# A hybrid recurrence and differential-attention layer on Trainium2: one exponential for the scores of two attention steps

## The chip, the cores and the metric

The kernel runs on all 8 cores of one Trainium2 chip, one batch row of the input on each core. The cores do the same work on different data and exchange nothing. Time is device microseconds (us) of the slowest core. The engines of a core are TensorE (PE, matmuls and transposes; PEld is its weight load), ScalarE (ACT), VectorE (DVE), GpSimd (POOL) and SyncE (SP, which only issues transfers here). Scores and sums are made in PSUM, which the kernel uses as 8 banks of 512 fp32 columns on 128 partitions.

## The reference, cut to what matters

```python
def diff_attention(q, k, v, rel_bias, lam):      # q,k (B,S,H,2,64), v (B,S,H,128)
    ...
        s1 = jnp.einsum("bhqd,bhkd->bhqk", q1i, k1) * scale + bias
        s2 = jnp.einsum("bhqd,bhkd->bhqk", q2i, k2) * scale + bias
        p1 = jax.nn.softmax(jnp.where(mask, s1, NEG_INF), axis=-1)
        p2 = jax.nn.softmax(jnp.where(mask, s2, NEG_INF), axis=-1)
        p = (p1 - lam * p2).astype(vt.dtype)
        return jnp.einsum("bhqk,bhkv->bhqv", p, vt)

def reference(x, ...):                            # x (8, 4096, 1024)
        h = rms_norm(x, norm_gain[l])
        z = jnp.einsum("bsd,de->bse", h, w_in[l])          # 1024 -> 6144
        ...
        y_lru = rg_lru(causal_depthwise_conv(x_lru, ...), ...) * jax.nn.silu(g_lru)
        q = rms_norm(zq, q_norm_gain[l])
        k = rms_norm(zk, k_norm_gain[l])
        att = rms_norm(diff_attention(q, k, zv, rel_bias, lam), subln_gain[l]) * (1.0 - lam_init)
        y_att = att.reshape(bsz, s, ATT_WIDTH) * jax.nn.silu(g_att)
        x = x + jnp.einsum("bse,ed->bsd", jnp.concatenate([y_lru, y_att], axis=-1), w_out[l])
```

Eight heads, 4096 positions, causal. Each head has two softmaxes, called components here; both use the same values. The relative-position bias differs from a constant only near the diagonal.

## The kernel before, in words

Three stages follow one another. The first (to about 520 us) transposes the input into `xT` and computes the recurrence, unit by unit. The last (from about 2045 us) is the output projection. Between them lie the heads, where the change is.

**Tiles.** A head's 4096 positions are 16 chunks of 256. A step is one chunk of queries `qc` against one chunk of keys `ks`; a head has NST = 136 of them, all heads NG = 1088. `CHUNKS` takes the query chunks as 15, 0, 14, 1, 13, 2 and so on, and a chunk has `qc + 1` steps: first the diagonal one (`ks == qc`), then `ks = qc - 1`, then the others. Only the first two of a chunk are biased: DVE multiplies their exponentials by a table of factors (`factor`, L801).

**Slots.** The heads run in slots, one step in each. TensorE handles two slots at a time (`tensor_heads`), in this order: `scores` of both steps (L525, eight matmuls of 256 columns, four for each step), then whichever `weighted_sum` calls the table `PV_AT` places in the two slots (L546, eight matmuls of 129 columns for each), then the filling: pieces of the next head's projections (`projection_piece`, L493, eight matmuls of 256 columns for two slots), and now and then transposes (L504, L511). The scores of head 0 start at slot 136, so that the first 136 slots are projections alone, and the last head's 136 slots have no projections.

**The table of weighted sums.** `weighted_sums` lets a chunk's first sum come at least three slots after the last sum of the chunk ahead, and lets at most two sums stand in a slot. So a pair of slots holds none, one, two, three or four sums. TensorE's order is that of the program, and the change does not touch it.

**Banks and their waits.** Step g writes its scores into the banks `b = (g % 2) * 2` and `b + 1`: banks 0 and 1 for an even step, 2 and 3 for an odd one. Banks 4 and 5 hold the sums, 6 and 7 what fills. Before it writes, `scores` waits for the exponential of the step two before:

```python
        if g >= 2:
            pe.wait_ge(s_exp, g - 1)
```

ScalarE (`scalar_heads`) takes the exponential of step g (L676), 1024 columns from two banks to `pt[g % 8]` in bf16, or 2 times 384 where the step is diagonal; it waits for `s_qk`, which counts steps whose scores are done, and it adds one to `s_exp`. Once in eight slots each it also squares a projection (`zsq`, L682) and takes a tanh (`tg`, L687), both in odd slots behind the exponential. `weighted_sum` waits for `s_exp`, and for `s_fac` where the step is biased. DVE works down one list, `DVE_ORDER`, in which a `factor` waits for `s_exp` too, and everything behind it in the list waits with it.

The eight buffers `pt` let the sums lag behind the exponentials. Between scores and exponentials there are just the four banks.

Of the kernel before, what the change touches and what calls it, by code (L numbers as in the profile page):

```python
# [8 lines left out]
BF16 = mybir.dt.bfloat16  # L9
AF = mybir.ActivationFunctionType  # L10
# [92 lines left out]
NG = 8 * NST  # L103
ORDER = [15, 14] + list(range(14))
PIDX = {p: i for i, p in enumerate(ORDER)}
NPT, NAC, NOT, NYN, NYA = 8, 2, 3, 4, 3
# [3 lines left out]
def step(g):  # L110
    h, i = divmod(g, NST)
    return (h,) + STEPS[i]


def biased(g):
    _, qc, ks = step(g)
    return ks >= qc - 1
# [2 lines left out]
FAC_BEFORE = [0]  # L120
for _g in range(NG):
    FAC_BEFORE.append(FAC_BEFORE[-1] + (1 if biased(_g) else 0))


def weighted_sums():
# [123 lines left out]
def build():  # L249
# [20 lines left out]
    ps = nc.alloc_psum_tensor("ps", [128, 8, 512], F32)  # L270
    psb = {b: ps[:, b, :].bitcast(BF16) for b in (6, 7)}
    sb = Arena(nc)
# [31 lines left out]
    sb = Arena(nc, pre)  # L304
# [6 lines left out]
    sb = Arena(nc, xa_at)  # L311
    hk8 = sb("hk8", [128, 8, 256], F32)

    sb = Arena(nc, stage)
# [1 line left out]
    Vb = [sb("Vb%d" % i, [128, 32, 130], BF16) for i in range(2)]  # L316
    sg = [sb("sg%d" % i, [128, 32, 128], BF16) for i in range(2)]
    wh = [wh0, sb("wh1", [128, 8, 512], BF16)]
    pt = [sb("pt%d" % i, [128, 2, 512], BF16) for i in range(NPT)]
    zsq = [sb("zsq%d" % i, [128, 512], F32) for i in range(2)]  # L320
    zg = [sb("zg%d" % i, [128, 512], F32) for i in range(2)]
    zst = [sb("zst%d" % i, [128, 16], F32) for i in range(2)]
# [9 lines left out]
    sb = Arena(nc, stage)  # L332
    xres = [sb("xres%d" % i, [128, D], F32) for i in range(2)]
    ores = [sb("ores%d" % i, [128, D], F32) for i in range(2)]
    sb = Arena(nc, xT_at)
# [26 lines left out]
    s_qk, s_exp, s_fac, s_pv = (sem(n) for n in ("s_qk", "s_exp", "s_fac", "s_pv"))  # L362
# [225 lines left out]
    def scalar_engine(act):  # L588
        act.wait_ge(s_lprod, 1)
        act.activation(out=small[:, SM_LS + 2:SM_LS + 4], in_=small[:, SM_LS:SM_LS + 2], func=AF.Exp).then_inc(s_lexp, 1)  # L590
        act.wait_ge(d_const, 96)
        act.activation(out=small[:, SM_T0:SM_T0 + 8], in_=cvec[:, CV_LL:CV_LL + 8], func=AF.Exp, scale=-1.0).then_inc(s_act, 1)
        act.wait_ge(s_act, 1)
        act.activation(out=small[:, SM_T0 + 8:SM_T0 + 16], in_=small[:, SM_T0:SM_T0 + 8], func=AF.Ln, bias=1.0).then_inc(s_lexp, 1)
        scalar_recurrence(act)
        scalar_heads(act)
        for tb in range(32):
            act.wait_ge(s_ores, 2 * tb + 2)
            act.dma_start(out=out_d[tb * 128:(tb + 1) * 128, :], in_=ores[tb % 2][:]).then_inc(d_ores[tb % 2], 16)
        for i in range(2):  # L600
            act.wait_ge(d_ores[i], 16 * 16)
# [64 lines left out]
    def scalar_heads(act):  # L666
        for s_ in range(NSLOT):
            g = s_ - NST
            if 0 <= g < NG:
                h, qc, ks = step(g)  # L670
                w = 384 if ks == qc else 512
                b = (g % 2) * 2
                if g >= NPT:
                    act.wait_ge(s_pv, g - NPT + 1)
                act.wait_ge(s_qk, g + 1)
                act.activation(out=pt[g % NPT][:, :, 0:w], in_=ps[:, b:b + 2, 0:w], func=AF.Exp).then_inc(s_exp, 1)  # L676
            for kind, n in ACT_AT.get(s_, []):
                if kind == "zs":
                    act.wait_ge(s_pA, n + 1)
                    if n >= 2:  # L680
                        act.wait_ge(s_red, n - 1)
                    act.activation(out=zsq[n % 2][:], in_=ps[:, 6, :], func=AF.Square).then_inc(s_zs, 1)  # L682
                else:
                    act.wait_ge(s_pB, n + 1)
                    if n >= 2:
                        act.wait_ge(s_sg, n - 1)
                    act.activation(out=tg_[n % 2][:], in_=ps[:, 7, :].rearrange("p (t x) -> p t x", t=2)[:, :, 128:256], func=AF.Tanh, scale=0.5).then_inc(s_th, 1)  # L687
# [477 lines left out]
```

## Time and profile before

| | |
|---|---|
| median of 3 runs | 2274.6 us (2273.04 to 2274.79) |
| the profiled execution: its own time | 2294.68 us |
| its span on the slowest core, core 5 | 2292.9 us |
| spans of the eight cores | 2257.1 to 2292.9 us |
| mean granted TensorE clock of the cores | 0.941 (core 5) to 0.966 |
| busy share on core 5 | PE 89%, ACT 64%, DVE 54%, POOL 26% |
| exponentials L676, count and mean | 1088, 1003 ns |

The profile is one execution, seen on its slowest core. A granted clock of 1 is 2.4 GHz and 0.5 is 1.2 GHz, and a mean between them says how a stretch was divided; core 5 also shows 0.81 in one stretch. In the timelines, a row merges like instructions that follow one another: start, length of the whole row, engine, line, operation, tiles, count, and in brackets the idle time ahead of it and who ended it. A matmul's end is modelled and overlaps the start of the next, so the step from one row's start to another's is the number to go by.

### The profile page before, as it was taken

The numbers are of one execution on the slowest core, as the hardware profiler recorded it, in microseconds if no ns is written. First come the engines' busy times: TensorE is split into PE (matmuls) and PEld (weight loads), VectorE is DVE, ScalarE is ACT, GpSimd is POOL, SyncE is SP. The second block draws the span as 40 slices with busy tenths as digits, with TensorE's granted clock in tenths as the row PEclk, the third lists the DMA queues.
The fourth block names the chain that finished last, engine by engine and source line by source line (L and its number), as shares of the span: only waits on it lengthen the run. The fifth ranks groups of instructions, "written<-read, shape, count | busy, mean of one in ns | idle before, by whom it ended". The sixth has DMA issues, their size and how long they took to land.

```text
span 2292.9 us, 63307 instructions; the slowest of 8 cores (2257.1 to 2292.9 us)
## 1 busy us (share of the span) xinstructions
PE 2034.3 (89%) x20370; PEld 1383.3 (60%) x20370; DVE 1240.6 (54%) x3115; ACT 1466.1 (64%) x1813; POOL 596.7 (26%) x991
## 2 busy tenths in 40 slices
PE   5778888958899999999999999999999987759999
PEld 3443333327677777777777777777777765534444
DVE  4667777765455555556556555556656553431211
ACT  3767777751566787777777777777777777750000
POOL 5532112113322323323323332333323321210000
PEclk9889998768888999999999999999999999989999
DMA  8323212020200200200020020020000003116664
GB/s 174 118 77 50 41 31 40 21 37 7 20 8 8 26 7 9 26 7 9 8 25 9 8 25 9 8 27 8 8 8 8 8 18 72 36 65 209 223 231 171
DMA packets 112417, 108.90 MB, mean 47 GB/s; under 512 B 55107, under 2 KB 97516, under 8 KB 112108
## 3 DMA queue, kind: packets, MB, share of 16 engines
q1 hardware_dynamic: 56252, 72.87, 10.5%
q0 software_dynamic: 51248, 15.21, 6.8%
q10 hardware_dynamic: 4608, 16.78, 1.8%
q8 instruction: 185, 3.03, 0.5%
q14 instruction: 124, 1.02, 0.2%
HBM read 86.47 MB, written 33.57 MB: 52 GB/s over the span
## 4 chain that ended last, share of the span: by engine, by line
PE 69%; issue 11%; DVE 9%; ACT 7%; DMA 3%; POOL 1%; DVEq 1%; ACTq 0%; SPq 0%; POOLq 0%
PE ps L546 22%; PE ps L493 15%; PE ps L525 10%; PE ps L582 9%; PE ps L430 7%; ACT pt L676 4%; PE ps L475 2%; DMA mixc<-mixscr 2%; PE ps L424 1%; DVE accs L855 1%; PE ps L504 1%; DVE hh L779 1%; DVE gg L753 1%; ACT L633 1%; DVE ot L867 1%
## 5 line engine op out<-in xcount | busy, mean ns | idle before, releaser
L676 ACT ACTIVATE pt<-ps 128x1024 bf16<-128x1024 f32 (+1 forms) x1088 | 1024.3, 1003 | 279.8 <-PE ps L525 272.7
L546 PE MATMUL ps<-Vb,pt 128*128 128x129 bf16 x8448 | 587.6, 225 | 30.1 <-DVE pt L801 17.3
L546 PEld LDWEIGHTS ps<-Vb,pt 128*128 128x128 bf16 x8448 | 507.2, 100 | 135.0 <-issue 133.5
L493 PE MATMUL ps<-wh,xT 128*128 128x256 bf16 x4096 | 542.9, 279 | 38.4 <-DVE qk L831 18.8
L493 PEld LDWEIGHTS ps<-wh,xT 128*128 128x128 bf16 x4096 | 385.6, 100 | 103.8 <-issue 59.2
L525 PE MATMUL ps<-qk 64*128 64x256 bf16 (+1 forms) x4352 | 361.3, 273 | 68.6 <-ACT pt L676 66.8
L525 PEld LDWEIGHTS ps<-qk 64*128 64x128 bf16 x4352 | 158.6, 95 | 207.6 <-issue 165.9
L430 PE MATMUL ps<-xT,wl 128*128 128x512 bf16 x1024 | 258.7, 408 | 4.0 <-DVE gg L753 2.7
L582 PE MATMUL ps<-wo,mixc 128*128 128x512 bf16 x1024 | 222.8, 381 | 14.5 <-DMA mixc<-mixscr 14.5
L987 POOL TENSOR_TENSOR zst<-zst,mh 128x8 f32<-128x8 f32 x128 | 213.9, 1671 | 27.2 <-POOL zst L983 26.9
L430 PEld LDWEIGHTS ps<-xT,wl 128*128 128x128 bf16 x1024 | 106.3, 104 | 143.5 <-issue 62.8
L582 PEld LDWEIGHTS ps<-wo,mixc 128*128 128x128 bf16 x1024 | 100.2, 98 | 136.9 <-issue 18.0
L831 DVE COPY qk<-ps 128x512 bf16<-128x512 bf16 x128 | 54.1, 423 | 217.5 <-PE ps L504 216.9
L983 POOL TENSOR_SCALAR zst<-zst 128x8 f32<-128x8 f32 x128 | 26.3, 206 | 483.9 <-DVE zst L815 483.9
L727 DVE TENSOR_TENSOR ores<-ps,xres 128x512 f32<-128x512 f32 x64 | 44.2, 691 | 193.4 <-PE ps L582 193.4
L855 DVE COPY accs<-ps 128x516 f32<-128x516 f32 x128 | 88.3, 690 | 90.9 <-PE ps L546 89.8
L886 DVE SCALAR_TENSOR_TENSOR yn<-ot,tl,sg 128x128 bf16<-128x128 f32 x256 | 83.6, 368 | 96.1 <-POOL tl L999 93.4
L682 ACT ACTIVATE zsq<-ps 128x512 f32<-128x512 f32 x128 | 76.9, 601 | 89.4 <-PE ps L493 74.4
L960 POOL TENSOR_SCALAR w<-w 128x512 f32<-128x512 f32 x64 | 53.4, 835 | 301.2 <-ACT w L642 301.2
L992 POOL TENSOR_TENSOR tl<-accs 128x2 f32<-128x2 f32 x128 | 29.1, 227 | 372.2 <-DVE accs L855 372.2
L801 DVE TENSOR_TENSOR pt<-pt,eb 128x768 bf16<-128x768 bf16 (+1 forms) x248 | 97.7, 423 | 26.0 <-ACT pt L676 25.8
L808 DVE TENSOR_TENSOR zg<-ps,gain 128x512 f32<-128x512 f32 x128 | 88.2, 689 | 40.4 <-ACT zsq L682 39.5
(87 smaller groups left out, 2004.9 us busy)
## 6 DMA issues: line engine op xcount, KB each, us to landing
xa<-x SPq DMA_DIRECT2D x32, 512.0 KB, 3.8
mixc<-mixscr SPq DMA_DIRECT2D x8, 2048.0 KB, 11.6
xres<-x SPq DMA_DIRECT2D x32, 512.0 KB, 5.4
out<-ores ACTq DMA_DIRECT2D x32, 512.0 KB, 5.4
mixscr<-ylb SPq DMA_DIRECT2D x64, 128.0 KB, 1.8
wh<-w_in POOLq DMA_DIRECT2D x32, 256.0 KB, 7.9
mixscr<-yat SPq DMA_DIRECT2D x128, 64.0 KB, 1.6
wl<-w_in POOLq DMA_DIRECT2D x16, 256.0 KB, 6.8
```

Of the source, the lines that this page charges most:

```text
L430: m = pe.matmul(ps[:, bank, :], w[:, k, :], xT[:, k, tc * 512:(tc + 1) * 512], start=(k == 0), stop=(k == 7))
L493: m = pe.matmul(ps[:, bank, t * 256:(t + 1) * 256], xT[:, k, (2 * p + t) * 128:(2 * p + t + 1) * 128], wh[h % 2][:, k, w0:w0 + 256], start ...
L525: m = pe.matmul(ps[:, b + c, kbl * 256:kbl * 256 + w], qk[h % 2][64 * c:64 * c + 64, 1, (2 * ks + kbl) * 128:(2 * ks + kbl + 1) * 128], qk ...
L546: m = pe.matmul(ps[:, 4 + j, c * 129:c * 129 + 129], p_[:, c, o:o + 128], Vb[h % 2][:, 2 * ks + kbl, 0:129], start=(first and kbl == 0 and ...
L582: m = pe.matmul(ps[:, n % 8, :], mixc[tc % 2][:, e, j * 128:(j + 1) * 128], wo[:, e, half * 512:(half + 1) * 512], start=(e == 0), stop=(e ...
L676: act.activation(out=pt[g % NPT][:, :, 0:w], in_=ps[:, b:b + 2, 0:w], func=AF.Exp).then_inc(s_exp, 1)
L682: act.activation(out=zsq[n % 2][:], in_=ps[:, 6, :], func=AF.Square).then_inc(s_zs, 1)
L801: v.tensor_tensor(out=p_[:, :, lo:lo + w], in0=p_[:, :, lo:lo + w], in1=eb[:, h, e0:e0 + w].unsqueeze(1).to_broadcast([128, 2, w]), op=ALU ...
L808: v.tensor_tensor(out=zg[n % 2][:].rearrange("p (t x) -> p t x", t=2), in0=ps[:, 6, :].rearrange("p (t x) -> p t x", t=2), in1=gain[:].uns ...
L855: v.tensor_copy(out=accs[m % NAC][:], in_=ps[:, 4:6, 0:258]).then_inc(s_acc, 1)
L886: v.scalar_tensor_tensor(out=yn[m % NYN][:, j, :], in0=ot[m % NOT][:, j, :], scalar=tl[m % NYN][:, 10 + j:11 + j], in1=sg[h % 2][:, 2 * qc ...
L987: g.tensor_tensor(out=z[:, 8:16], in0=z[:, 0:8], in1=mh8[:], op=ALU.pow).then_inc(s_zr, 1)
```

## The change

A pair of slots (steps g0 even and g0 + 1) is whole where neither step is diagonal. There the exponential of the even step is dropped, and the odd step's place takes one exponential over banks 0 to 3, 2048 columns, which adds 2 to `s_exp`. The eight `pt` buffers become one tensor so that two neighbours can be written together; their places in memory stay. Pairs with a diagonal step keep two exponentials. 424 of the 544 pairs are whole, so 848 exponentials become 424. No wait of TensorE, DVE or GpSimd changes in the code.

```diff
+def whole_pair(g):
+
+    g0 = g - g % 2
+    return all(step(k)[1] != step(k)[2] for k in (g0, g0 + 1))
...
-    pt = [sb("pt%d" % i, [128, 2, 512], BF16) for i in range(NPT)]
+    ptall = sb("pt", [128, NPT, 2, 512], BF16)
+    pt = [ptall[:, i, :, :] for i in range(NPT)]
...
     def scalar_heads(act):
         for s_ in range(NSLOT):
             g = s_ - NST
-            if 0 <= g < NG:
+            if 0 <= g < NG and whole_pair(g):
+                if g % 2:
+                    if g >= NPT:
+                        act.wait_ge(s_pv, g - NPT + 1)
+                    act.wait_ge(s_qk, g + 1)
+                    act.activation(out=ptall[:, g % NPT - 1:g % NPT + 1, :, :], in_=ps[:, 0:4, :], func=AF.Exp).then_inc(s_exp, 2)
+            elif 0 <= g < NG:
```

ScalarE's own queue at the start of the first head's attention, before (`pt0` is the diagonal step of chunk 15, `pt1` its second; `zsq` and `tg` are the projections' square and tanh):

```order
L676 ACTIVATE pt0_86<-ps 128x2x384 [waits s_qk]
L676 ACTIVATE pt1_87<-ps 128x1024 [waits s_qk]
L676 ACTIVATE pt2_88<-ps 128x1024 [waits s_qk]
L676 ACTIVATE pt3_89<-ps 128x1024 [waits s_qk]
L682 ACTIVATE zsq0_94<-ps 128x512 [waits s_pA,s_red]
L676 ACTIVATE pt4_90<-ps 128x1024 [waits s_qk]
L676 ACTIVATE pt5_91<-ps 128x1024 [waits s_qk]
L676 ACTIVATE pt6_92<-ps 128x1024 [waits s_qk]
L676 ACTIVATE pt7_93<-ps 128x1024 [waits s_qk]
L687 ACTIVATE tg0_102<-ps 128x256 [waits s_pB,s_sg]
```

and the same place now (lines are those of the changed kernel; a row that ends in x2 stands for two in a row):

```order
L689 ACTIVATE pt_86<-ps 128x2x384 [waits s_qk]
L689 ACTIVATE pt_86<-ps 128x1024 [waits s_qk]
L681 ACTIVATE pt_86<-ps 128x2048 [waits s_qk]
L695 ACTIVATE zsq0_87<-ps 128x512 [waits s_pA,s_red]
L681 ACTIVATE pt_86<-ps 128x2048 [waits s_qk] x2
L700 ACTIVATE tg0_95<-ps 128x256 [waits s_pB,s_sg]
```

Two exponentials of a whole pair have become one at the place of the second; the square and the tanh keep their places behind it.

TensorE's queue in the same stretch, which is the same before and now (before's lines):

```order
L525 MATMUL ps<-qk0_79 128x256 [waits s_tev,s_exp]
L525 MATMUL ps<-qk0_79 128x256 x3
L525 MATMUL ps<-qk0_79 128x256 [waits s_tev,s_exp]
L525 MATMUL ps<-qk0_79 128x256 x3
L546 MATMUL ps<-Vb0_81,pt2_88 128x129 [waits s_exp,s_vc]
L546 MATMUL ps<-Vb0_81,pt2_88 128x129 x7
L546 MATMUL ps<-Vb0_81,pt3_89 128x129 [waits s_exp,s_vc]
L546 MATMUL ps<-Vb0_81,pt3_89 128x129 x7
L493 MATMUL ps<-wh1_85,xT_43 128x256 [waits d_wh1,s_vc,s_sg]
L493 MATMUL ps<-wh1_85,xT_43 128x256 x7
```

The waits on `s_exp` ahead of a pair's scores stand where they stood; what has moved is the moment at which ScalarE raises `s_exp` for the even step.

## Rows read from the trace of the kernel before

**Rows 1.** The page: span, busy times, chain of waits by engine.
```profile
span 2292.9 us, 63307 instructions; the slowest of 8 cores (2257.1 to 2292.9 us)
PE 2034.3 (89%) x20370; PEld 1383.3 (60%) x20370; DVE 1240.6 (54%) x3115; ACT 1466.1 (64%) x1813; POOL 596.7 (26%) x991
PE 69%; issue 11%; DVE 9%; ACT 7%; DMA 3%; POOL 1%; DVEq 1%; ACTq 0%; SPq 0%; POOLq 0%
```

**Rows 2.** Busy time by stretch: heads 0, 1, 5, 7; then two short stretches.
```profile
core 5: us, PE busy (x) PEld busy (x) DVE busy (x) ACT busy (x) POOL busy (x), PEclk, DMA share, GB/s
592.00:790.00 198.00, 192.09 (x2189) 146.72 (x2188) 102.49 (x306) 140.75 (x168) 56.75 (x99) 0.83 0.13 17
790.00:974.00 184.00, 172.75 (x2217) 135.57 (x2216) 105.18 (x319) 140.98 (x169) 56.79 (x100) 0.98 0.10 15
...
1522.00:1703.00 181.00, 169.31 (x2212) 133.02 (x2208) 105.46 (x319) 140.48 (x169) 53.11 (x96) 1.00 0.04 9
...
1886.00:2043.00 157.00, 125.05 (x1629) 88.61 (x1627) 63.63 (x224) 124.67 (x136) 32.14 (x72) 0.93 0.19 45
...
1905.00:1912.00 7.00, 3.96 (x50) 2.29 (x50) 3.81 (x15) 6.47 (x9) 2.42 (x5) 1.00 0.00 0
1912.10:1918.90 6.80, 6.08 (x55) 5.37 (x56) 3.36 (x11) 2.56 (x3) 2.45 (x6) 0.50 0.76 114
```

**Rows 3.** The page's group of the exponentials, with ScalarE's idle time before them.
```profile
L676 ACT ACTIVATE pt<-ps 128x1024 bf16<-128x1024 f32 (+1 forms) x1088 | 1024.3, 1003 | 279.8 <-PE ps L525 272.7
```

**Rows 4.** Timeline of TensorE, six pairs of slots in head 4.
```profile
1460.06 0.61 PE L525 MATMUL ps<-qk 64*128 64x256 bf16 x8
...
1463.06 0.61 PE L525 MATMUL ps<-qk 64*128 64x256 bf16 x8
...
1465.50 0.64 PE L525 MATMUL ps<-qk 64*128 64x256 bf16 x8
...
1468.19 0.56 PE L525 MATMUL ps<-qk 64*128 64x256 bf16 x8
...
1470.57 0.61 PE L525 MATMUL ps<-qk 64*128 64x256 bf16 x8
1471.12 1.05 PE L493 MATMUL ps<-wh,xT 128*128 128x256 bf16 x8
...
1472.24 0.39 PE L525 MATMUL ps<-qk 64*128 64x256 bf16 x4
1473.15 0.40 PE L525 MATMUL ps<-qk 64*128 64x256 bf16 x4 [0.52 <-ACT pt L676]
1473.59 1.88 PE L546 MATMUL ps<-Vb,pt 128*128 128x129 bf16 x30
...
1476.28 0.56 PE L525 MATMUL ps<-qk 64*128 64x256 bf16 x8
```

**Rows 5.** Timeline of ScalarE in the same stretch.
```profile
1471.07 1.94 ACT L676 ACTIVATE pt<-ps 128x1024 bf16<-128x1024 f32 x2 [0.71 <-PE ps L525]
1472.89 0.61 ACT L682 ACTIVATE zsq<-ps 128x512 f32<-128x512 f32 x1
1473.37 1.96 ACT L676 ACTIVATE pt<-ps 128x1024 bf16<-128x1024 f32 x2
```

**Rows 6.** ScalarE's groups by form: busy, mean ns of one.
```profile
L676 ACT ACTIVATE pt<-ps 128x1024 bf16<-128x1024 f32 x960 | 934.1, 1028 | 252.2 <-PE ps L525 248.8
L682 ACT ACTIVATE zsq<-ps 128x512 f32<-128x512 f32 x128 | 76.9, 601 | 89.4 <-PE ps L493 74.4 <-DMA mixscr<-ylb 14.8
```

**Rows 7.** TensorE's waits, heads 0 to 6 (592 to 1886 us).
```profile
PE ps L525 <- ACT pt L676: 41.4, 96, 0.6
PE ps L546 <- DVE pt L801: 16.3, 33, 1.2
PE ps L493 <- DVE qk L831: 9.3, 7, 1.4
PE ps L546 <- DVE accs L855: 2.7, 9, 0.6
```

**Rows 8.** The same, last head (1886 to 2043 us).
```profile
PE ps L525 <- ACT pt L676: 25.4, 48, 1.1
```

**Rows 9.** VectorE's factors in heads 2 to 6 (974 to 1886 us).
```profile
L801 DVE TENSOR_TENSOR pt<-pt,eb 128x768 bf16<-128x768 bf16 (+1 forms) x155 | 60.6, 423 | 15.5 <-ACT pt L676 15.3 <-issue 0.2
```

**Rows 10.** Scores in the last head at half clock, timeline of TensorE.
```profile
1914.43 1.03 PE L525 MATMUL ps<-qk 64*128 64x256 bf16 x8
```

## The prediction

> **What bounds the kernel now.** I read the page first. TensorE is busy for 89% of the span and holds 69% of the chain of waits; ScalarE is busy for 64% and holds 7% of the chain [rows 1]. The page's group of the exponentials then shows which of the two waits for the other: ScalarE stood idle 272.7 us for TensorE's scores [rows 3], while TensorE stood idle for exponentials only 41.4 us in heads 0 to 6 and 25.4 us in the last head [rows 7, 8]. So ScalarE has room nearly everywhere. The busy times by stretch say the same: a head takes 181 to 184 us for its 68 pairs of slots, about 2.7 us each, with TensorE busy 94% and ScalarE 77% of it; the last head, without projections, takes 157 us, or 2.3 us a pair, with both near 80% [rows 2]. Shortening ScalarE's work is therefore worth little. What matters is when scores may start.
>
> The timelines show that. TensorE's pairs differ in length with the number of weighted sums that the table puts in them. From scores to scores, the pair with three sums takes 3.00 us, two pairs with two sums take 2.44 and 2.69 (the second has a transpose), the pair with none takes 1.67, and the pair with four takes 4.04, of which 0.52 is a wait for ScalarE [rows 4]. ScalarE takes two exponentials in 1.94 us [rows 5]. The 1.67 us pair is possible only because the four banks work as two halves: while ScalarE reads banks 2 and 3, TensorE already writes 0 and 1. Scores started at 1472.24, in the middle of the exponentials of 1471.07 to 1473.01, and the second half at 1473.15, 0.14 us after those ended [rows 4, 5].
>
> **The change part by part.** *Removed and added:* 848 exponentials go and 424 come. From 128x512 to 128x1024 an ACTIVATE grows from 601 to 1028 ns [rows 6], so 0.834 ns a column and 174 ns besides. For 2048 columns that is 1.88 us. Two take 1.94 us, so each pair saves ScalarE 0.06 us, 25 us in all, on an engine that others rarely wait for: worth 0 by itself. What covers it is TensorE's own work; where that cover is gone the saving is already in the chain below.
>
> *Moved:* the wait. Scores of an even step used to need the exponential of the even step before, which ended about 1 us ahead of its neighbour. Now both banks' halves come free together. And the exponential starts only when both steps' scores are there. So behind a whole pair nothing overlaps any more between scores and exponential:
> 0.61 (eight score matmuls) + 0.11 (the first exponential started 0.50 after scores that take 0.39 for one step: 1470.57 to 1471.07) + 1.88 + 0.14 = **2.74 us** [rows 4 to 6].
> No whole pair can be shorter. TensorE's sums and projections lie beside the 1.88 us; a pair whose own work is under 2.74 us is stretched to it, and a longer one keeps its length and loses any wait for ScalarE that it has. Queued behind the scores' wait on TensorE are that pair's sums and projections, hence everybody.
>
> *Heads 0 to 6.* By the table of sums, their 371 whole pairs hold 69 with no sum, 21 with one, 184 with two, 35 with three and 62 with four. None: 69 x (2.74 - 1.67) = 74. One: halfway between 1.67 and 2.44, so 21 x 0.69 = 14. Two: 0.30 and 0.05 by turns, 184 x 0.175 = 32. Three and four: nothing. Together 120. Against it, TensorE's 41.4 us of waits for exponentials [rows 7] stand in long pairs that follow short ones (the 0.52 of rows 4), and go: -41. Its waits for DVE (16.3 + 9.3 + 2.7 = 28 us) partly disappear in the new idle time; I take half, -14. That leaves +65. A check on the six pairs of rows 4: they took 16.22 us and would take 3.00 + 2.74 + 2.74 + 2.38 (mixed, unchanged) + 2.74 + 3.52 = 17.12; 0.90 for six pairs is 71 us for 476.
>
> *Last head.* Own work without projections is below 2.74 in nearly every pair, so 53 whole pairs x 2.74 = 145; the 15 mixed ones have exponentials of 1.03 and 0.81 and the same two latencies, some 2.2 us each, 33; and a few four-sum pairs wait for DVE, 2. That is 180 against 157: +23.
>
> *The square and tanh* (0.6 and 0.4 us) follow the pair's exponential, start when the projections are done, that is about when the next scores start, and fit beside those 0.72 us: nothing. If the projection comes late, the exponential behind it does; bounded by 128 x 0.3 = 38 us, and I take 0, since a pair with projections pending is a long one.
>
> *Factors.* In 32 whole pairs the even step is biased. Its factor now starts about 1 us later, and DVE's list stands still behind it. A factor takes 0.42 us [rows 9] and the sum that needs it comes three slots on, so TensorE doesn't wait; what stands behind it can. Bounds 0 and 32 x 1 = 32 us; I take 0, since DVE is busy only 58% here [rows 2].
>
> *The clock.* Idle TensorE lowers the granted clock: in the last head it averages 0.93, that is 14% of the time at the 1.2 GHz level, and after seven microseconds with TensorE 57% busy 6.8 us at that level followed, after which it came back to 2.4 GHz [rows 2]. Scores take 1.03 us there instead of 0.61 [rows 10], so a pair on the 2.74 chain grows by 0.42. In the last head, pairs with up to two sums will have TensorE busy for 22 to 51% of 2.74 us. If half of that head runs at 1.2 GHz, 33 pairs less the 8 of now, +10. In heads 0 to 6 the pairs without sums sink to 57%, and I add 2. Together +12.
>
> **Sum:** 65 + 23 + 12 = +100 us. The profiled execution took 2294.7 us; core 5 had granted 0.83 in head 0, which took 198 us there against 184 in head 1 [rows 2], so that run is 20 us over the median of 2274.6. The sum is 2395 against that execution, and against the median **2375 us**.
>
> The unknown is the wide exponential, which nothing before shows. Above: no saving at all, 2 x 1.028 = 2.06 us, chain 2.91, +0.17 in some 325 short pairs, +55. Below: 0.834 x 2048 = 1.71 without any fixed part, chain 2.57, about -36. I take 1.88, as both form rows lie on one line.
>
> **The rivals.**
> *The clock sinks throughout* (10%). For it: every pair without sums now has a long idle stretch. Against it: a half clock itself fills TensorE's time and brought the full clock back each time. If in heads 0 to 6 a fifth of the time ran at 1.2 GHz, some 100 pairs, their own work (2.5 us) would exceed the chain by up to 2 us or add 0.42: about +65, and **2440 us**. The Trainium skill (TensorE: Matmul & The Clock Gate, Loop structure matters more than you think) says that whether matmuls stay warm follows from the loop nest, and here waiting moves inside the loop; by it this rival gains weight, the sum above stays.
> *The chain is shorter than reckoned* (5%), because TensorE catches up in long pairs what it lost in short ones: only the last head and the pairs without sums pay, about **2315 us**. Against it: a bank's wait can't be made up later.
> *Nothing happens* (2%): the serial chain lies inside TensorE's own work. That needs 2.44 us pairs to be the shortest; rows 4 show 1.67. **2275 us**.
> *Faster* (3%): ScalarE's 25 us are saved and the 66.8 us of waits for it shrink by as much, **2255 us**. It decides from the point where the four-bank exponential is under 2.44 - 0.86 = 1.58 us, 0.69 ns a column plus fixed part, in two-sum pairs; the form rows give 0.83. The Trainium skill (ScalarE: Activation LUTs, Rules for kernel authors) budgets about 0.3 us for each ACTIVATE besides its elements, by which 424 fewer would save 127 us of ScalarE, on an engine with 270 us of idle time. The row's 0.06 us a pair speaks against that size.
>
> **How the numbers follow.** The chain theory has 80%, with the predicted time. The rest of the rivals have 20% as given. The range of 2335 to 2430 takes in both bounds of the wide exponential and the unpriced factors and squares; outside lie nothing, faster, the shorter chain and most of the clock rival. About 0.2% (4.5 us) is what a measurement of this kernel can tell from no change. Slower 0.95, same 0.02, faster 0.03.
>
> **What would show it.** Right: 424 exponentials of 128x2048 at 1.85 to 1.92 us; scores of pairs without sums 2.7 to 2.8 us apart; TensorE's waits for exponentials rising from 67 us to over 250; ScalarE's idle time before exponentials rising too; heads of 190 to 194 us and a last head of 180 to 195. Wrong: pairs at 1.67 us still there, a wide exponential over 2 us, or a mean granted clock under 0.9 in heads 1 to 6.

## The result and the profile after

The changed kernel is slower by 4.3%: the ratio of its runs to those of the kernel before is 1.043, with a 95% interval of 1.0409 to 1.0452. On 2274.7 us that is +98 us, or 2372 us; +100 and 2375 were predicted. The slowest core of the profiled execution spans 2369.0 us. The median over all four of its runs, 2423 us, includes two in which one die was disturbed, and is not used here. A second set of runs gave 1.0417 (1.0393 to 1.0442).

The page of the changed kernel, whose lines answer to [rows 1, 3]:

```profile
span 2369.0 us, 61984 instructions; the slowest of 8 cores (2353.6 to 2369.0 us)
PE 2011.8 (85%) x20316; PEld 1372.2 (58%) x20370; DVE 1242.5 (52%) x3115; ACT 1457.5 (62%) x1389; POOL 598.8 (25%) x991
PE 59%; ACT 19%; issue 9%; DVE 7%; DMA 3%; POOL 1%; DVEq 1%; ACTq 0%; SPq 0%; POOLq 0%
L681 ACT ACTIVATE pt<-ps 128x2048 bf16<-128x2048 f32 x424 | 795.9, 1877 | 347.8 <-PE ps L532 345.2
```

No engine has noticeably more to do, and yet the span grew. (TensorE's busy time is lower by 22 us mainly because the core shown before had a granted clock of 0.83 in head 0 [rows 2], and the core shown here 1.00.) ScalarE's share of the chain went from 7% to 19%, while its idle time for TensorE's scores rose as well: the wide exponential alone waits 345 us for scores. Together with TensorE's longer waits for the exponential, shown below, that is what a serial chain looks like. The wide exponential takes 1877 ns; 1.88 us was reckoned.

The timeline of TensorE for the same six pairs of slots in head 4 as in [rows 4]:

```profile
1474.80 0.61 PE L532 MATMUL ps<-qk 64*128 64x256 bf16 x8
...
1477.81 0.61 PE L532 MATMUL ps<-qk 64*128 64x256 bf16 x8
...
1480.54 0.62 PE L532 MATMUL ps<-qk 64*128 64x256 bf16 x8 [0.23 <-ACT pt L681]
...
1483.29 0.63 PE L532 MATMUL ps<-qk 64*128 64x256 bf16 x8
...
1485.74 0.61 PE L532 MATMUL ps<-qk 64*128 64x256 bf16 x8
1486.28 1.05 PE L500 MATMUL ps<-wh,xT 128*128 128x256 bf16 x8
...
1488.47 0.63 PE L532 MATMUL ps<-qk 64*128 64x256 bf16 x8 [1.03 <-ACT pt L681]
1489.15 2.04 PE L553 MATMUL ps<-Vb,pt 128*128 128x129 bf16 x30
...
1491.99 0.28 PE L532 MATMUL ps<-qk 64*128 64x256 bf16 x2
```

and ScalarE's, whose columns are those of [rows 5]:

```profile
1486.45 1.88 ACT L681 ACTIVATE pt<-ps 128x2048 bf16<-128x2048 f32 x1 [1.00 <-PE ps L532]
1488.23 0.59 ACT L695 ACTIVATE zsq<-ps 128x512 f32<-128x512 f32 x1
1489.20 1.88 ACT L681 ACTIVATE pt<-ps 128x2048 bf16<-128x2048 f32 x1 [0.38 <-PE ps L532]
```

From scores to scores the six pairs take 3.01, 2.73, 2.75, 2.45, 2.73 and 3.52 us, 17.19 in all; before it was 16.22, and 17.12 was predicted for them. The pair without sums is the plainest. Its scores start at 1485.74, the exponential 0.71 us later, when both steps are done; it ends at 1488.33, and the next scores start 0.14 us after that. TensorE had run out of work at about 1487.4 and stood idle for 1.03 us. The four-sum pair behind it lost its wait of 0.52 us and went from 4.04 to 3.52.

### The profile page after: what moved, and what is told of

Same layout as the page of the kernel before. It is cut to its first block, busy times and chain, and to the rows that moved or that the text cites. A ratio compares the mean times of both kernels' runs of the same rounds, so it can differ in the third digit from the quotient of the medians.

```text
span 2369.0 us, 61984 instructions; the slowest of 8 cores (2353.6 to 2369.0 us)
## 1 busy us (share of the span) xinstructions
PE 2011.8 (85%) x20316; PEld 1372.2 (58%) x20370; DVE 1242.5 (52%) x3115; ACT 1457.5 (62%) x1389; POOL 598.8 (25%) x991
## 4 chain that ended last, share of the span: by engine, by line
PE 59%; ACT 19%; issue 9%; DVE 7%; DMA 3%; POOL 1%; DVEq 1%; ACTq 0%; SPq 0%; POOLq 0%
PE ps L553 17%; ACT pt L681 16%; PE ps L532 12%; PE ps L500 11%; PE ps L589 8%; PE ps L437 6%; DMA mixc<-mixscr 2%; PE ps L482 2%; PE ps L431 1%; DVE hh L792 1%; DVE gg L766 1%; PE ps L511 1%; DVE accs L868 1%; ACT pt L689 1%; PE ps L468 1%
## 5 line engine op out<-in xcount | busy, mean ns | idle before, releaser
L681 ACT ACTIVATE pt<-ps 128x2048 bf16<-128x2048 f32 x424 | 795.9, 1877 | 347.8 <-PE ps L532 345.2
L500 PE MATMUL ps<-wh,xT 128*128 128x256 bf16 x4096 | 530.6, 275 | 39.4 <-DVE qk L844 19.6
L532 PE MATMUL ps<-qk 64*128 64x256 bf16 (+1 forms) x4352 | 350.4, 272 | 169.9 <-ACT pt L681 154.7
L500 PEld LDWEIGHTS ps<-wh,xT 128*128 128x128 bf16 x4096 | 379.6, 98 | 100.5 <-issue 60.5
L437 PE MATMUL ps<-xT,wl 128*128 128x512 bf16 x1001 | 248.0, 398 | 5.8 <-DVE gg L766 2.7
L689 ACT ACTIVATE pt<-ps 128x768 bf16<-128x768 f32 (+1 forms) x240 | 205.1, 907 | 54.7 <-PE ps L532 46.6
```

The costliest lines, as they stand in the source:

```text
L437: m = pe.matmul(ps[:, bank, :], w[:, k, :], xT[:, k, tc * 512:(tc + 1) * 512], start=(k == 0), stop=(k == 7))
L500: m = pe.matmul(ps[:, bank, t * 256:(t + 1) * 256], xT[:, k, (2 * p + t) * 128:(2 * p + t + 1) * 128], wh[h % 2][:, k, w0:w0 + 256], start ...
L532: m = pe.matmul(ps[:, b + c, kbl * 256:kbl * 256 + w], qk[h % 2][64 * c:64 * c + 64, 1, (2 * ks + kbl) * 128:(2 * ks + kbl + 1) * 128], qk ...
L681: act.activation(out=ptall[:, g % NPT - 1:g % NPT + 1, :, :], in_=ps[:, 0:4, :], func=AF.Exp).then_inc(s_exp, 2)
```

## The experiments

All were run on eight cores. What is called the heads' time is read from the traces: from the first score matmul of head 0 to the last of head 7, the median over the cores. It is 1427.9 us before and 1523.0 in the changed kernel: that is +95 us, so nearly the whole difference of the two kernels lies there. Likewise a "pair" is the time from one pair's first score matmul to the next pair's, over all cores.

**The change again**, as a yardstick.

> The change itself once more, as the yardstick beside the three edits. Chain theory (scores 0.61, latency 0.11, wide exponential 1.88, latency 0.14, one behind the other): 4.3% over the kernel before, some 2372 us. A theory of chance (the slower time belongs to the chip or the run): anywhere within 1% of the kernel before.

Ratio 1.0417 (1.0393 to 1.0442), +95 us. The slower time belongs to the kernel.

**Serial, but with two exponentials.** This takes the wide instruction away and keeps the chain.

```diff
-                    act.activation(out=ptall[:, g % NPT - 1:g % NPT + 1, :, :], in_=ps[:, 0:4, :], func=AF.Exp).then_inc(s_exp, 2)
+                    act.activation(out=pt[(g - 1) % NPT][:, :, :], in_=ps[:, 0:2, :], func=AF.Exp)
+                    act.activation(out=pt[g % NPT][:, :, :], in_=ps[:, 2:4, :], func=AF.Exp).then_inc(s_exp, 2)
```

> In a whole pair two exponentials of 1024 columns as before, but both behind the wait for both steps' scores, and the count raised only by the second, by 2. The wide instruction is gone, the serial chain is kept. Chain theory: 0.61 + 0.11 + 1.94 + 0.14 = 2.80 us for a pair, 0.06 longer than the change in some 320 short pairs, so 15 to 20 us over the change: 2385 to 2395 us. Rival (the wide four-bank read itself is what costs): back to within 10 us of the kernel before, 2265 to 2285 us.

Ratio 1.0539 (1.0503 to 1.0575): +123 us, 2397 us. In the timeline of TensorE, then ScalarE, for the pair without sums that stands at the same place:

```profile
1504.72 0.61 PE L532 MATMUL ps<-qk 64*128 64x256 bf16 x8
...
1507.51 0.79 PE L532 MATMUL ps<-qk 64*128 64x256 bf16 x8 [1.09 <-ACT pt L682]
```
```profile
1505.43 1.02 ACT L681 ACTIVATE pt<-ps 128x1024 bf16<-128x1024 f32 x1 [1.00 <-PE ps L532]
1506.35 1.02 ACT L682 ACTIVATE pt<-ps 128x1024 bf16<-128x1024 f32 x1
```

0.71 to the first exponential, 1.94 for both, 0.14 to the next scores: 2.79 us. The width of the instruction costs nothing; it saves something. Pairs without sums have a median of 2.80 us, as reckoned, against 2.73 in the change. The heads' time is 24 us over the change's, a little more than the 15 to 20 expected: four-sum pairs too grew, from a mean of 3.36 to 3.46 us, which the chain doesn't account for.

**Only the late release.** Each exponential starts as soon as its own scores are there; both report at the second's end.

```diff
-                if g % 2:
-                    ...
-                    act.activation(out=ptall[...], in_=ps[:, 0:4, :], func=AF.Exp).then_inc(s_exp, 2)
+                b = (g % 2) * 2
+                if g >= NPT:
+                    act.wait_ge(s_pv, g - NPT + 1)
+                act.wait_ge(s_qk, g + 1)
+                e_ = act.activation(out=pt[g % NPT][:, :, :], in_=ps[:, b:b + 2, :], func=AF.Exp)
+                if g % 2:
+                    e_.then_inc(s_exp, 2)
```

> In a whole pair two exponentials, each starting as soon as its own step's scores are there, as before; only the release is late: the count rises by 2 with the second. Chain theory: the start latency falls from 0.72 to 0.50 us and 1.88 becomes 1.94, so 2.58 us a pair: +45 to +65 us over the kernel before, 2320 to 2340 us. Rival (the late start is the whole cost, the release is hidden): within 10 us of the kernel before.

Ratio 1.0236 (1.021 to 1.0262): +54 us, 2328 us. In the timeline of TensorE, then ScalarE, for the same pair without sums:

```profile
1472.17 0.61 PE L532 MATMUL ps<-qk 64*128 64x256 bf16 x8
1472.71 1.05 PE L500 MATMUL ps<-wh,xT 128*128 128x256 bf16 x8
...
1474.75 0.78 PE L532 MATMUL ps<-qk 64*128 64x256 bf16 x8 [0.88 <-ACT pt L681]
```
```profile
1472.66 1.94 ACT L681 ACTIVATE pt<-ps 128x1024 bf16<-128x1024 f32 x2 [0.71 <-PE ps L532]
```

0.49 to the first exponential, 1.94 for both, 0.15 to the next scores: 2.58 us.

**Only the late start.** Both exponentials wait for both steps' scores, and each reports when it ends.

```diff
-                    act.activation(out=ptall[:, g % NPT - 1:g % NPT + 1, :, :], in_=ps[:, 0:4, :], func=AF.Exp).then_inc(s_exp, 2)
+                    act.activation(out=pt[(g - 1) % NPT][:, :, :], in_=ps[:, 0:2, :], func=AF.Exp).then_inc(s_exp, 1)
+                    act.activation(out=pt[g % NPT][:, :, :], in_=ps[:, 2:4, :], func=AF.Exp).then_inc(s_exp, 1)
```

> In a whole pair two exponentials, both behind the wait for both steps' scores, but each raises the count by 1 when it ends, so that banks 0 and 1 come free early. Chain theory: scores of the even step overlap the second exponential; what stays in series is the odd step's scores: 0.14 + 0.30 + 0.11 + 1.94 = about 2.5 us a pair: +30 to +50 us over the kernel before, 2305 to 2325 us. Rival (only the late release costs): within 10 us of the kernel before. Rival (start and release add up separately): the excess of this run and that of the late release together make that of the serial pair of exponentials.

Ratio 1.0208 (1.0168 to 1.0248): +47 us, 2322 us. The time is in the range, but not for the reason that was expected, a serial 2.5 us in each short pair. TensorE's timeline, then ScalarE's:

```profile
1459.91 0.61 PE L532 MATMUL ps<-qk 64*128 64x256 bf16 x8
1460.45 1.05 PE L500 MATMUL ps<-wh,xT 128*128 128x256 bf16 x8
...
1461.79 0.40 PE L532 MATMUL ps<-qk 64*128 64x256 bf16 x4 [0.18 <-ACT pt L681]
```
```profile
1460.62 1.02 ACT L681 ACTIVATE pt<-ps 128x1024 bf16<-128x1024 f32 x1 [0.93 <-PE ps L532]
1461.54 1.02 ACT L682 ACTIVATE pt<-ps 128x1024 bf16<-128x1024 f32 x1
```

The pair without sums takes 1.88 us to the next even scores, which start 0.15 us after the first exponential ends; the odd step's scores, and what stands behind them, wait for the second. The next pair pays for that: four-sum pairs keep their median of 4.04 us, where the change has 3.39. Only in the last head, where most pairs are short, do the pairs with two sums show the 2.5 us (median 2.57). Late start and late release add up to 101 us where both together cost 123. So neither alone is the cost, and some 22 us come only with both (24 in the heads' time).

**The last head alone.**

```diff
-    return all(step(k)[1] != step(k)[2] for k in (g0, g0 + 1))
+    return g0 >= 7 * NST and all(step(k)[1] != step(k)[2] for k in (g0, g0 + 1))
```

> The wide exponential only in the 53 whole pairs of the last head, which has no projections. Chain theory: +23 (the prediction's term) to +33 us (head 7 took 190 us in the profile of the changed kernel against 157): 2298 to 2308 us. Rival (the cost arises in heads 0 to 6 alone): within 5 us of the kernel before.

Ratio 1.0146 (1.0081 to 1.021), +33 us, at the upper end of the 23 to 33 expected. In the traces head 7 takes 187 us against 155, and the others are unchanged.

**By the number of sums in the pair.** Three kernels split the 424 wide exponentials by the table of weighted sums: those with three or four, none, and one or two. The diff is that of the first; the others have `sums == 0` and `sums in (1, 2)`.

```diff
-    return all(step(k)[1] != step(k)[2] for k in (g0, g0 + 1))
+    sums = sum(len(PV_AT.get(NST + k, [])) for k in (g0, g0 + 1))
+    return sums >= 3 and all(step(k)[1] != step(k)[2] for k in (g0, g0 + 1))
```

> The wide exponential only in the 111 whole pairs that hold three or four weighted sums, whose own TensorE work is over the 2.74 us of the chain. Chain theory: nothing waits, 0 to +6 us: 2270 to 2281 us; the 0.06 us a pair that ScalarE saves could give at most -6 us. Rival (every wide exponential costs the same, 98 us / 424 = 0.23 us): +26 us, 2300 us.

> The wide exponential only in the 79 whole pairs without a weighted sum, own work 1.67 us or less. Chain theory: each is stretched by 1.07 us or more (79 x 1.07 = 85 us), but the long pair behind it loses its waits for ScalarE (some 40 us): +30 to +55 us, 2305 to 2330 us. Rival (every wide exponential costs the same): 79 x 0.23 = +18 us, 2293 us.

> The wide exponential only in the 234 whole pairs with one or two weighted sums. Chain theory: each goes to 2.73 us and nothing is given back in long pairs, since these follow pairs without sums, which stay at 1.66 us: one sum 21 x 0.39 = 8, two sums 184 x 0.17 = 31, last head 28 x 0.65 = 18, together +55 to +65 us, 2330 to 2340 us, with the four-sum pairs still at 4.04 us. Rival (every wide exponential costs the same, 0.23 us): +54 us too, so the time does not tell these apart, the steps from scores to scores do: 0.23 us more in each pair of these kinds, however long it was. Rival (what is given back in long pairs comes from all short pairs alike): +35 to +45 us, and four-sum pairs shortened towards 3.4 us.

Of the last one only the profiled execution can be compared, 2344.8 us, so it has no ratio. The heads' time from the traces serves for all three:

| wide exponential in | count | ratio (interval) | heads' time, over before |
|---|---|---|---|
| pairs with 3 or 4 sums | 111 | 1.001 (0.9977 to 1.0042) | +4 us |
| pairs with no sum | 79 | 1.0083 (1.005 to 1.0115) | +22 us |
| pairs with 1 or 2 sums | 234 | none | +64 us |
| all whole pairs (the change) | 424 | 1.043 (1.0409 to 1.0452) | +95 us |

The first line tells the chain from an equal price: 111 wide exponentials cost nothing that can be measured in the runs where TensorE has over 2.74 us of its own work. A price of 0.23 us on each would have been +26 us, outside the interval. Of the +4 us in the traces, 3 lie in the last head (155.1 to 158.3 us), where five pairs with three sums, without projections, took 2.39 us and now 2.95. The three lines add up to 90 of the 95 us.

The pairs without sums cost 19 us in the runs, under the 30 to 55 expected, and their ratio alone would fit the rival of an equal price. TensorE's timeline says otherwise:

```profile
1465.54 0.61 PE L533 MATMUL ps<-qk 64*128 64x256 bf16 x8
1466.08 1.05 PE L501 MATMUL ps<-wh,xT 128*128 128x256 bf16 x8
...
1468.27 0.78 PE L533 MATMUL ps<-qk 64*128 64x256 bf16 x8 [1.03 <-ACT pt L682]
1469.09 1.88 PE L554 MATMUL ps<-Vb,pt 128*128 128x129 bf16 x30
...
1471.78 0.34 PE L533 MATMUL ps<-qk 64*128 64x256 bf16 x4
```

The pair goes from 1.67 to 2.73 us, and the four-sum pair behind it from 4.04 to 3.51. Over heads 0 to 6 the 69 pairs without sums cost 69 us (mean 1.82 to 2.82) and the 76 four-sum pairs, diagonal ones included, give back 46 (3.93 to 3.35 and 4.16 to 3.44); one-sum pairs give 6 more. I had counted on 40 us that come back; it was some 60, the last head included. With the wide form in one- and two-sum pairs instead, the pattern is turned round (TensorE's timeline again):

```profile
1471.59 0.61 PE L533 MATMUL ps<-qk 64*128 64x256 bf16 x8
...
1474.33 0.63 PE L533 MATMUL ps<-qk 64*128 64x256 bf16 x8 [0.23 <-ACT pt L682]
...
1479.53 0.61 PE L533 MATMUL ps<-qk 64*128 64x256 bf16 x8
...
1481.19 0.39 PE L533 MATMUL ps<-qk 64*128 64x256 bf16 x4
1482.10 0.40 PE L533 MATMUL ps<-qk 64*128 64x256 bf16 x4 [0.52 <-ACT pt L690]
```

The heads' time grew by 64 us, within the 55 to 65 expected. A two-sum pair takes 2.74 us, the pair without sums 1.66 as before, and the four-sum pair still waits its 0.52 us. So what is given back comes only behind pairs without sums.

**More work to hold the clock.** The changed kernel, with matmuls added in the last head whose result nobody reads:

```diff
             for s_ in (s0, s0 + 1):
                 for g in PV_AT.get(s_, []):
                     weighted_sum(pe, g)
+            if s0 - NST >= 7 * NST + 8 and s0 - NST < NG and sum(len(PV_AT.get(s_, [])) for s_ in (s0, s0 + 1)) <= 2:
+                pe.wait_ge(s_tev, 128)
+                for kbl in range(8):
+                    pe.matmul(ps[:, 6, 0:256], qk[1][:, 1, kbl * 128:(kbl + 1) * 128], qk[1][:, 0, 0:256], start=True, stop=True)
```

> The change, and in the last head's pairs with up to two weighted sums eight extra matmuls of 256 columns into the idle bank 6, whose result nobody reads: 0.9 to 1.0 us more of TensorE's own work, which still lies inside the 2.74 us chain. Theory that the clock lengthens the last head (granted 0.88 to 0.91 there, pairs without sums at 3.1 us instead of 2.74): clock back to 0.97 or more, head 7 shorter by 5 to 12 us than in the change, despite more work. Rival (the clock costs nothing, the excess over 2.74 us is another wait): head 7 as long as in the change or longer.

Busy times of the last head, in the change and then here (columns as in [rows 2]):

```profile
1925.00:2115.00 190.00, 130.70 (x1617) 96.47 (x1618) 63.96 (x224) 123.35 (x83) 32.10 (x72) 0.88 0.16 38
```
```profile
1928.00:2107.50 179.50, 153.41 (x1997) 115.37 (x1997) 63.58 (x223) 123.28 (x82) 32.09 (x72) 1.00 0.17 40
```

These are the page's cores, 4 and then 1. On the others the granted clock went from 0.90 to 0.92 up to 0.98 to 1.00. TensorE was busy 23 us longer, and the head became shorter: 180.1 us against 185.0, medians over the cores, at the lower edge of the 5 to 12 us expected; on core 4 alone it was 8 us. Pairs without sums fell from a mean of 3.10 to 2.80 us, four-sum pairs from 3.53 to 2.80, while mixed pairs grew by the added work. The whole run's ratio, 1.0407 (1.0349 to 1.0465), can't tell 5 us from nothing; the traces can.

## Why the prediction was right

**The chain.** 0.61 + 0.11 + 1.88 + 0.14 = 2.74 us was predicted for every short pair. Over the whole pairs, the median of those without sums is 2.73, of those with one sum 2.73, with two 2.74. The wide exponential came at 1877 ns, on the line through the two forms [rows 6]. The two experiments that changed members of the sum moved it by just those: 2.80 with two exponentials, 2.58 with these and the early start.

**The terms.** Heads 0 to 6 were to cost 65 and the clock 2 there; they cost 64.5. The last head was to cost 23 and the clock 10 there; it cost 29.6, and 32 when it alone was changed. Its 53 whole pairs took 155 us, where I had 145 before the clock's part, and its mixed pairs some 29, where I had 33. That heads 0 to 6 fit to 3 us is in part luck, for two errors inside that sum cancel. Pairs without sums cost 68, not 74, one-sum pairs 8, not 14, as some of them were longer than their typical length, and two-sum pairs 31, where I had 32: 107 instead of 120. Against these 12 us too much stand some 10 too much on the other side: four-sum pairs gave back 45, where I had 41 for TensorE's waits for exponentials and 14 for its waits for DVE, 55 in all. The waits for DVE in heads 0 to 6 fell from 28 to 18.5 us, so the 14 was somewhat high; all of it lies in the waits for factors (17.3 to 6.5 us over the whole run). That late factors would hold others up, by up to 32 us, does not show there: its waits for other work of DVE grew by under 1 us.

**The clock.** It sank in the last head, from 0.93 [rows 2] to 0.88 on the page's core and 0.90 to 0.92 on the others, and nowhere else: heads 1 to 6 stayed at 0.99 to 1.00, as the row for head 4 shows.

```profile
1348.00:1540.00 192.00, 172.72 (x2208) 134.88 (x2208) 105.85 (x320) 139.29 (x116) 57.23 (x100) 0.99 0.08 13
```

That rules out the rival of 2440 us. For the last head the experiment with added matmuls shows that about 5 us of the 30, or more, are the clock's, since it also lengthened the mixed pairs. The cores of the changed kernel's own trace say the same: core 4 spent 44 us of its last head at the 1.2 GHz level and took 189 us, the five cores that spent 34 us there took 185. Before, it was 17 to 21 us. At that rate some 15 us more of half clock cost about 7 us, an estimate from these figures. I had 10, but from a premise that missed: that half of the head would run at 1.2 GHz. It was 17 to 23% of it, and a microsecond there cost more than the 0.42 us in a pair that I had put on it.

The Trainium skill (TensorE: Matmul & The Clock Gate, Loop structure matters more than you think) puts warmth down to the loop nest. The last head agrees; in heads 1 to 6 the wait of 1.03 us that moved inside the loop left the granted clock at 0.99 to 1.00.

**What missed.** I expected TensorE's waits for exponentials at over 250 us. They are:

```profile
PE ps L532 <- ACT pt L681: 154.7, 200, 2.4
PE ps L532 <- ACT pt L689: 11.5, 35, 0.6
PE ps L553 <- DVE pt L814: 6.5, 19, 0.8
```

The two lines for exponentials are 166 us together, up from 67. The 250 was not worked out from the terms. They would have given a better number: 69 x 1.03 for pairs without sums, about 92 x 0.25 for half of the two-sum pairs and some 45 x 1 in the last head is 139 us.

**The rivals.** "Nothing happens" and "faster" needed pairs that could hide 2.74 us; they exist, and where only they were changed nothing happened, but they are a quarter. "The chain is shorter" (2315 us) had it that long pairs make up for the two-sum pairs too. Long pairs did give back 45 us, but only behind pairs without sums; the two-sum pairs of heads 0 to 6 cost 31 us, and with the wide form in one- and two-sum pairs alone the heads took 64 us more. The 0.06 us saved by each merge is real: a pair on the chain takes 2.80 us with two exponentials and 2.73 with one, and the heads' times differ by 24 us. It was bought with the overlap. The Trainium skill (ScalarE: Activation LUTs, Rules for kernel authors) budgets about 0.3 us, besides its elements, for an ACTIVATE whose bias is a pointer operand. The exponentials here name no bias, and two back to back cost 0.06 us more than one of twice the width, 1.94 against 1.88; that measured figure is the one to go by here. No version beat the kernel before: the best, with the wide form in long pairs only, equals it within 0.4%.

## What to carry to other kernels

When two instructions that read the two halves of a double buffer are merged, the buffer has become single: the producer waits for the end of the whole, the consumer for the whole to be filled. Reckon the new chain (fill, latency, read, latency) and hold it against the producer's own work in each period, not against its mean: here the mean pair of 2.6 us (1427.9 us for 544) lay near the chain's 2.74, and it was the spread of 1.67 to 4.04 that cost 4%. In the experiments merging was free only where the period was longer than the chain already.

## What the hardware showed that was not expected

In the last head of the changed kernel, 23 us more of TensorE work made the stretch 5 us shorter in the median of the cores and 8 us on core 4, as the granted clock went from 0.88 (core 4) and 0.90 to 0.92 (the others) to 0.98 to 1.00. An exponential over four PSUM banks is read at the same rate as over two: 768, 1024 and 2048 columns took 814, 1028 and 1877 ns, that is 0.836 and 0.829 ns for each further column. A square over one bank, 512 columns in 601 ns, lies on the same line.
